# Output weight tiles split inside the attention, and suffix sums in two fp32r passes

**Trace summary.** One profiled execution on the slowest core, in us unless ns is written; L12 is line 12 of the kernel. 1 busy time (PEld: TensorE's weight loads), 2 busy tenths in 40 slices (PEclk: granted clock), 3 DMA queues, 4 the chain that ended last, 5 costly groups with the idle time before them and its releaser, 6 DMA issues.

```text
span 2837.7 us, 34408 instructions
## 1 busy us (share of the span) xinstructions
PE 2749.4 (97%) x12970; PEld 2215.1 (78%) x12970; DVE 1763.6 (62%) x2590; ACT 1112.4 (39%) x1534; POOL 62.4 (2%) x38
## 2 busy tenths in 40 slices
PE   8999999999999999999999999999999999979996
PEld 6888878686788887888878687788887878767875
DVE  6566656673665657556556573666658644478986
ACT  4121233675421214121233575421215443357775
POOL 0000000000000000000000000000000000011221
PEclk9999999999999999999999999999999999989998
DMA  7223243300423223222243100423322212279996
GB/s 201 89 89 98 93 83 83 62 2 27 134 89 106 101 89 104 89 89 90 93 91 83 40 1 27 134 89 98 109 96 76 78 60 75 101 267 360 382 366 232
DMA packets 245317, 324.40 MB, mean 114 GB/s; under 512 B 68480, under 2 KB 214024, under 8 KB 232800
## 3 DMA queue, kind: packets, MB, share of 16 engines
q1 hardware_dynamic: 237872, 309.83, 33.6%
q0 software_dynamic: 5584, 11.02, 1.4%
q10 hardware_dynamic: 1760, 2.23, 0.2%
HBM read 317.28 MB, written 14.16 MB: 117 GB/s over the span
## 4 chain that ended last, share of the span: by engine, by line
PE 87%; DVE 5%; DMA 2%; issue 2%; ACT 1%; DVEq 1%; SPq 1%; ACTq 0%; POOLq 0%
PE score L953 11%; PE score L954 11%; PE score L955 11%; PE acc L1297 8%; PE acc L1006 7%; PE acc L984 5%; PE acc L985 5%; PE acc L986 5%; PE score L1485 4%; PE acc L1066 3%; PE score L1045 3%; PE acc L1485 2%; PE turn L1054 2%; DMA arena<-in_expert_w_gate 1%; PE acc L1217 1%
## 5 line engine op out<-in xcount | busy, mean ns | idle before, releaser
L2166 DVE SCALAR_TENSOR_TENSOR x_T<-acc,x_T 128x512 f32<-128x512 f32 x352 | 243.1, 690 | 404.5 <-PE acc L986 404.2
L953 PE MATMUL score<-h_hi,gate_hi 128*128 128x512 f32 x704 | 275.6, 391 | 5.9 <-DVE gate_lo L2071 5.8
L953 PE MATMUL score<-h_hi,up_hi 128*128 128x512 f32 x704 | 275.5, 391 | 0.0
L954 PE MATMUL score<-h_lo,gate_hi 128*128 128x512 f32 x704 | 275.1, 391 | 0.0
L955 PE MATMUL score<-h_hi,gate_lo 128*128 128x512 f32 x704 | 274.9, 390 | 0.0
L955 PE MATMUL score<-h_hi,up_lo 128*128 128x512 f32 x704 | 273.9, 389 | 0.0
L954 PE MATMUL score<-h_lo,up_hi 128*128 128x512 f32 x704 | 273.9, 389 | 0.0
L984 PE MATMUL acc<-hid_hi,down_hi 128*128 128x512 f32 x640 | 250.4, 391 | 2.0 <-DVE x_T L2166 1.7
L986 PE MATMUL acc<-hid_hi,down_lo 128*128 128x512 f32 x640 | 249.1, 389 | 0.0
L985 PE MATMUL acc<-hid_lo,down_hi 128*128 128x512 f32 x640 | 249.1, 389 | 0.0
L1666 ACT ACTIVATE exp_tile<-probs 128x512 f32<-128x512 f32 x88 | 50.8, 625 | 407.8 <-DVE probs L2137 407.8
(11 more groups left out here) (469 smaller groups left out, 5889.8 us busy)
## 6 DMA issues: line engine op xcount, KB each, us to landing
weights<-in_ffn_w_gate SPq DMA_DIRECT2D x44, 1024.0 KB, 5.4
weights<-in_ffn_w_up SPq DMA_DIRECT2D x44, 1024.0 KB, 5.4
weights<-in_ffn_w_down SPq DMA_DIRECT2D x44, 1024.0 KB, 5.6
arena<-in_expert_w_gate SPq DMA_DIRECT2D x32, 1024.0 KB, 6.3
arena<-in_expert_w_up SPq DMA_DIRECT2D x32, 1024.0 KB, 7.1
weights<-in_expert_w_down SPq DMA_DIRECT2D x30, 1024.0 KB, 6.1
weights<-in_w_in SPq DMA_DIRECT2D x23, 1024.0 KB, 5.4
weights<-in_w_out SPq DMA_DIRECT2D x6, 1024.0 KB, 5.1
```

The lines of the kernel that those rows point to most:

```text
L953: mm(ps, hi[:, kc, cols], h_hi[:, kc, :], start=kc == 0, stop=False, skip_group_check=True)
L954: mm(ps, hi[:, kc, cols], h_lo[:, kc, :], start=False, stop=False, skip_group_check=True)
L2166: V.scalar_tensor_tensor(x_T[:, c, :], acc[c % 2][:, :], 0.25, x_T[:, c, :], ALU.mult, ALU.add).then_inc(acc_free[c % 2], 1)
```

**Timings so far.**

- time, median of 3 (range): 2842.35 us (2839.9 to 2842.84)
- the profiled execution's own time: 2839.53 us
- its span: 2837.7 us
- TensorE, VectorE, ScalarE busy: 2749.4, 1763.6, 1112.4 us
- mean granted clock of TensorE: 0.987 of full speed
- in 560 to 635 us (attention, first layer): TensorE, VectorE, ScalarE busy: 75.00, 56.45, 55.89 us
- in 635 to 690 us (stick-breaking and projection): the same: 52.80, 21.14, 39.12 us

**Computes.**

```python
def stick_breaking_attention(q, k, v):          # 4 heads of 64, 512 tokens
    ...
        z = jnp.einsum('bqhd,bkhd->bhqk', qb, k).astype(jnp.float32) * scale
        strict = kpos[None, :] < qpos[:, None]
        log_beta = jax.nn.log_sigmoid(z)
        log_rem = jnp.where(strict, jax.nn.log_sigmoid(-z), 0.0)
        suffix = lax.cumsum(log_rem, axis=3, reverse=True) - log_rem
        a = jnp.where(strict, jnp.exp(log_beta + suffix), 0.0).astype(v.dtype)
        return jnp.einsum('bhqk,bkhd->bqhd', a, v)
...
        o = jnp.concatenate([o_mla.reshape(b, s, -1), o_nsa.reshape(b, s, -1),
                             o_sb.reshape(b, s, -1)], axis=-1)   # 384 + 384 + 256 columns
        x = x + o @ w_out[l]                                      # 1024 x 1024
```

**Patch.** The suffix sums multiply the constants, copied once per layer into the fp32r tile `negatives`, with a high and a low fp32r part of the softplus (`s_hi`, `s_lo`, two buffers each): VectorE makes the high part by a copy and the low part by a subtraction, and TensorE runs two fp32r matmuls where it ran one in fp32. The softplus of head h waits for the suffix sum of head h-2 and no longer for that of h-1. ScalarE and VectorE split the first two loads of `w_out` (`split_out` 0 and 1) inside `attend`, after units 38 and 56, where they split them before behind it.

```diff
+SPLIT_AT = {38: 0, 56: 1}
...
+        s_hi = [split_at(f"s_hi{q}", [P, 3, S], "arena", 6144 + 3072 * q) for q in range(2)]
+        s_lo = [split_at(f"s_lo{q}", [P, 3, S], "arena", 7680 + 3072 * q) for q in range(2)]
+        negatives = split_at("negatives", [P, 2, P], "arena", 15360)
...
-                        m = mm(ps[:, o:o + S - j * P], cst("negtri"), sb_cols(hid, j, 0, S - j * P),
-                               start=False, stop=j == TB - 1, skip_group_check=True)
+                        for t in (s_hi[h % 2], s_lo[h % 2]):
+                            m = mm(ps[:, o:o + S - j * P], negatives[:, 1, :], sb_cols(t, j, 0, S - j * P),
+                                   start=False, stop=j == TB - 1 and t is s_lo[h % 2], skip_group_check=True)
                         for jj in range(j + 1, TB):
-                            m = mm(ps[:, o + (jj - j) * P:o + S - j * P], cst("negones"),
-                                   sb_cols(hid, jj, 0, S - jj * P),
-                                   start=False, stop=jj == TB - 1, skip_group_check=True)
+                            for t in (s_hi[h % 2], s_lo[h % 2]):
+                                m = mm(ps[:, o + (jj - j) * P:o + S - j * P], negatives[:, 0, :],
+                                       sb_cols(t, jj, 0, S - jj * P), start=False,
+                                       stop=jj == TB - 1 and t is s_lo[h % 2], skip_group_check=True)
...
 # ScalarE, in attend
                     if n >= 2:
                         head_out(n - 2)
+                    if n in SPLIT_AT:
+                        split_out(SPLIT_AT[n])
...
 # ScalarE, behind attend
-                split_out(0)
                 logs(0)
-                split_out(1)
                 logs(1)
...
 # VectorE, in attend
                         out_low(u["head"] // 2 - 1)
+                    if n in SPLIT_AT:
+                        split_out(SPLIT_AT[n])
...
                 def softplus(h):
                     dve.drain()
                     dve.wait_ge(log_ready, at(l, SB_HEADS, h + 1))
-                    if h >= 1:
-                        dve.wait_ge(suffix_full, at(l, SB_HEADS, h))
+                    if h >= 2:
+                        dve.wait_ge(suffix_full, at(l, SB_HEADS, h - 1))
+                    if h == 0:
+                        V.tensor_copy(negatives[:, :, :].rearrange("p a b -> p (a b)"),
+                                      const[:, _CONST["negones"][0]:_CONST["negtri"][1]])
                     for b, n in SB_BANKS:
                         V.scalar_tensor_tensor(hid[:, b, 0:n], sb_bank[h % 2][b][:, 0:n], 0.0, sb_e[:, b, 0:n],
                                                ALU.max, ALU.add)
                     dve.drain()
-                    strictly(lambda f, mask: V.tensor_tensor(f(hid), f(hid), mask, ALU.mult)).then_inc(sp_ready, 1)
+                    strictly(lambda f, mask: V.tensor_tensor(f(hid), f(hid), mask, ALU.mult))
+                    dve.drain()
+                    whole, hi, lo = (t[:, :, :].rearrange("p a b -> p (a b)")[:, 0:2 * S + 2 * P]
+                                     for t in (hid, s_hi[h % 2], s_lo[h % 2]))
+                    V.tensor_copy(hi, whole)
+                    dve.drain()
+                    V.tensor_tensor(lo, whole, hi, ALU.subtract).then_inc(sp_ready, 1)
...
 # VectorE, behind attend
-                split_out(0)
                 softplus(0)
                 add_out("p", 0)
-                split_out(1)
                 add_out("p", 1)
                 softplus(1)
```

More of the change, by code:

```diff
@@ L1674, in slices, with attend @@
                 split_weights(l, ph, 2, NSL - 1, tile=ph)
-            def attend(l, per, u0, n_units, info, fr, fbase, head0, dest, sink):
+            def attend(l, per, u0, n_units, info, fr, fbase, head0, dest, sink, split_out):
                 def exps(n):
@@ L1777, in mix @@
                         fn(gates_e[:, :, :], gates[:, :, :], ACT.Exp, scale=-1.0).then_inc(gate_exp, 1)
-                attend(l, NU, 0, NU, unit_info, l, BM, T_LIN, o_T, False)
                 def split_out(j):
@@ L1785, in split_out @@
                     fn(out_hi[j % 2][:, :], slot[ld % 3][:, 0:1536], ACT.Copy).then_inc(out_hi_ready, 1)
+                attend(l, NU, 0, NU, unit_info, l, BM, T_LIN, o_T, False, split_out)
                 def logs(h):
@@ L2209, in slices, with attend @@
                 down(NSL - 1, True)
-            def attend(l, per, u0, n_units, info, sink):
+            def attend(l, per, u0, n_units, info, sink, split_out):
                 def maxima(n):
@@ L2389, in mix, with split_out @@
                                       ).then_inc(rope_ready, 1)
-                attend(l, NU, 0, NU, unit_info, False)
+                def split_out(j):
+                    dve.wait_ge(out_hi_ready, at(l, 4, j + 1))
+                    V.tensor_tensor(out_lo[P_LOAD[j] % 3][:, :], slot[P_LOAD[j] % 3][:, 0:1536], out_hi[j % 2][:, :],
+                                    ALU.subtract).then_inc(out_split, 1)
+                attend(l, NU, 0, NU, unit_info, False, split_out)
                 def strictly(m_op):
```

**Estimate beforehand.** The prediction took TensorE to bound the attention and mostly the stick-breaking section. Four stalls, 10 us in all, less a gain of about 5.5 us gave +4.5 us, 2847 us, 8 times in 10 within 2834 to 2856.

**Effect.** Change in run time: +0.62%.

| | before | after |
|---|---|---|
| time, median (range) | 2842.35 us (2838.73 to 2842.97, 5 runs) | 2855.98 us (2854.18 to 2862.91, 5 runs) |
| ratio to before, 95% interval | | 1.0062 [1.0048, 1.0076] |
| profiled execution, its span | 2839.53, 2837.7 us | 2862.91, 2861.1 us |
| mean granted clock of TensorE in it | 0.987 | 0.982 |

The change made the kernel slower: by 0.5% as the two medians go, by 0.6% in the ratio. The profile after is of the longest of its five executions, so the traces differ by more (23.4 us) than the medians (13.6 us); the other four had a mean granted clock of 0.981 to 0.985.

What follows compares the result with a forecast made beforehand.

Steps and rivals of the forecast that it cites:

- four splits at 2.5 us each: Inside the attention: VectorE's wait and subtraction, nearly 4 us less 1 us of slack, idle TensorE 2.5 us each, 10 us in all.
- a gain of 5.5 us in the two sections behind the attention: Stick-breaking sections: cheaper suffix sums and the earlier start gain 2 to 3 us per layer, about 5.5 in all.
- TensorE saves 2 us per suffix sum: Stick-breaking section: two fp32r passes take 2.3 us in place of 4.25, 2 us saved in each of 8 heads.
- the longer work on VectorE eats the saving: Heads 0 and 1: the second suffix sum comes 2 us or so late and the saving of both is gone.
- one idle stretch of 5 us: Stick-breaking section: TensorE idles some 5 us before the second suffix sum.
- the earlier start of the sections: Start of the stick-breaking section: the first output tile's split leaves it, where TensorE waited 2.2 us per layer.
- The copy was priced at 1.4 us: Stick-breaking section: VectorE's added copy of 1280 columns per head takes about 1.4 us, as does the subtraction.

**Why the sign was right and the size was not.**

**The main cause.** The time rose from 2842.35 to 2855.98 us, by 13.6 us, because the first two weight splits of each layer stand inside the attention, right where VectorE must wait for ScalarE. With the splits moved alone the kernel was 11.6 us slower than before (1.0039 [1.0025, 1.0053]); with the fp32r suffix sums alone it was 2.5 us slower (1.0008, an interval that reaches 0.9998), both against the kernel before run beside them, at 2839.93 us. With the whole change kept and only VectorE's half of each split made two units after ScalarE's, the ratio to before was 1.0013 in place of 1.0062.

**What failed in short.** The forecast was +4.5 us: four splits at 2.5 us each, less a gain of 5.5 us in the two sections behind the attention. The splits cost 4.6 us each, 18.5 us in the trace and not 10, since the sum had the idle time and not the half clock and the short waits behind it. The gain of 5.5 us did not come: in the trace the two sections were 8.4 us longer together. Both errors go the same way. The time lies just inside the upper end of the forecast range, 2856 us, and the forecast gave "slower" no more chance than "within 0.2%" (0.40 each), so the sign was a lean and not a finding.

**Work in the slack of a pipeline.** The prediction said that TensorE sets the pace of the attention, that each split would make VectorE wait for ScalarE's 1.47 us copy and then work for 1.76 us, and that TensorE would idle 2.5 us for each. That mechanism was right: VectorE waited 2.18 us and worked 1.76, and TensorE idled 2.8 us, four times.

**The half clock, which the sum left out.** This is the term that was mis-sized. A split was priced at 2.5 us and cost 4.6 us: the heads around it start 17.75 us apart, and 13.12 us without a split. 2.8 us are idle time, and from less than 1 us behind it on the granted clock was 0.50 for 3.4 us, at the level of 1.2 GHz in place of 2.4. The trace of before had shown the same thing once: TensorE idled 2.20 us behind the attention, and a few microseconds later successive 128x512 fp32r matmuls started 0.43 us apart in place of 0.23. That the clock follows the idle time was tested by filling it: twelve useless repeats of a small matmul before each late one took the half clock away and made the kernel with the moved splits 4.9 us faster, 2846.64 against 2851.56 us. So of the 4.6 us about 3.3 are late input, the idle time included, and 1.2 to 1.4 the half clock. The Trainium skill, "TensorE: Matmul & The Clock Gate", Part 1, says that the throttled clock is the default state and that activity releases it. The trace agrees at the splits: all four idle stretches of 2.77 us were followed by a granted clock of 0.50, and with TensorE kept busy there it was 1.00. It did not hold for every idle stretch of about that length: in the trace of before a wait of 2.48 us, and with the whole change and the later low part one of 2.92 us, were followed by a whole clock.

**Two instructions, two units.** VectorE's wait for the copy was 2.18 us. Where it made its half two units later it found the high part ready, TensorE idled 1.16 us, its clock stayed whole, and a split cost 1.4 us. With fp32 suffix sums this kernel took 2837.81 us, 0.13% below before; the same work with the wait took 2851.56 us. So it was not the amount of work but where the second half stands that made the splits expensive. The wait is the likely reason; that the low part also stands among other units' work was not separated.

**Suffix sums at half the cost.** The prediction said that TensorE saves 2 us per suffix sum. At full clock the third one after took 2.8 us, where an fp32 one took 4.25, so the saving is 1.4 us. For heads 0 and 1 it said that the longer work on VectorE eats the saving, with one idle stretch of 5 us. It came as two, of 2.2 and 2.9 us, and each brought a half clock that makes the cheaper matmuls as long as before or longer: the first suffix sum took 4.4 us, the second 5.3 us at a clock of 0.50. The 5.5 us of gain that the prediction booked for both layers, the earlier start of the sections included, did not come; how its terms add up to 2 to 3 us per layer it does not say. The earlier start was worth what was booked: with the splits moved alone the sections took 67.3 and 67.2 us, against 70.6 and 69.3 before. The fp32r sums gained nothing: with them alone, and without the earlier start, the sections took 69.7 and 70.6 us.

**What holds the suffix sums back.** VectorE's conversion stands before the suffix sum and before ScalarE's next logarithms, so head 1 pays for it twice. With the 1.49 us subtraction left out (both passes on the high part, the low part missing) the sections took 64.8 and 65.1 us, 5 us less per layer, and the kernel 2825.06 us against 2842.48. About 3 us per layer of that are the shorter wait (1.6 us) and the second suffix sum at whole clock (1.5 us). Another 1.6 us per layer is a half clock ahead of the first suffix sum, behind a wait that the subtraction has no part in; it fell away for a reason that no run shows. So the passes themselves are cheap, and the subtraction costs a good part of what they save, less than the 5 us per layer suggest. The copy was priced at 1.4 us and took 0.83. The Trainium skill, "VectorE: DVE Perf Modes", section "Mode 2×_2P", says that an fp32 operation with a single source in SBUF, such as a copy, can run at twice the rate and that a `tensor_tensor` of two fp32 inputs cannot. The trace agrees: 1280 columns took 0.83 us as a copy and 1.49 us as a subtraction.

**What stays open.** By the medians the two parts alone, 11.6 and 2.5 us, add up to the whole, 13.6 us; by the ratios they multiply to 1.0047, just below the interval of the whole change, 1.0062 [1.0048, 1.0076]. So it is not clear that the two parts together cost more than apart. The traces would say so for the section, which took 74 us in the trace of the whole change and 68.0 and 70.4 us with the later low part, but the first is of its longest execution. Half clock falls differently there: in the first of these the clock was at half for over 10 us behind the second idle stretch in both layers; in the second it stayed whole behind a stretch of 2.92 us in one layer and fell behind one of 4.51 us in the other. What decides it was not separated, and idle time of 2 to 3 us alone does not.

**What to carry to other kernels.**

Idle time of an engine is not room for any work: a piece put on two engines in a row costs the one that waits the wait and its own work (2.18 and 1.76 us here), so start the second half only when the first is surely done. Where TensorE sets the pace, price a stall of two or three microseconds as the stall plus, at the worst, matmuls at half clock behind it (4.6 us for 2.8 us of idle time here); several stalls of that length had no half clock behind them. When a cheaper form of an operation needs a conversion, look for what else waits on the converted tile before booking the gain.

**What the runs showed of the hardware.**

- TensorE idle for 2.77 us inside the attention came back at a clock that fell to half (0.50) for 3.4 us, in eight cases of eight over two traces; idle for 1.16 us, with the second half of the split two units later, it kept the whole clock in four of four. Repeating small matmuls in the gap kept the clock at 1.00 and made the program 4.9 us faster.
- Elsewhere idle time of that length went either way: 2.16, 2.94 and 3.50 us were followed by half clock, and 2.17, 2.48 and 2.92 us by whole clock (1.00). The wait of 2.20 us ahead of the first output tile had half clock behind it in the kernel before and whole clock with the subtraction left out.
- A stall in the stick-breaking section of 2.94 us was followed by 10.8 us at a granted clock of 0.50, though TensorE was busy in all of it.
- At full clock, successive 128x512 fp32r matmuls started 0.23 us apart and 128x128 ones, in one suffix sum, 0.05 to 0.11 us apart.
- Ten fp32 matmuls over 2560 columns took 4.25 us, and twenty fp32r matmuls over twice the columns 2.8 us.
- On VectorE 1280 columns of fp32 took 0.83 us as a copy to fp32r and 1.49 us as a subtraction with an fp32r result.
